# A mixture of experts in 32-row groups: capacity by rank instead of one capacity for all

### Which function is being tuned?

```python
grp = jnp.argmax(grp_logits, axis=-1)                     # one of 4 groups
top_logit, top_idx = lax.top_k(exp_logits, TOP_K)         # 2 of its 8 experts
weights = p_grp * jax.nn.softmax(top_logit, axis=-1)
expert_id = (grp[:, None] * EXPERTS_PER_GROUP + top_idx).reshape(-1)
...
def expert_block(args):                                   # rows of one expert
    xb, e = args
    return (jax.nn.silu(xb @ w_gate[e]) * (xb @ w_up[e])) @ w_down[e]
```

```
layer 0: 33 34 42 32 55 27 51 64 47 114 55 49 55 37 101 120 33 25 38 35 32 27 27 51 33 48 69 60 36 25 35 46
layer 1: 17 14 8 28 30 15 34 16 31 32 22 34 27 22 37 19 38 75 47 40 44 84 97 79 19 7 18 11 22 18 8 31
```

### Which lines change?

Experts are ranked on the chip by the rows that they hold, and the capacity follows the rank. Experts 0, 1 and 2 keep ranks 0 to 2 and 96 rows (their weights are on the way before the counts are known). The other 29 get ranks 3 to 31, most rows first. In layer 0 ranks 3 to 6 get 4 groups of 32 rows, 7 to 12 three, 13 to 27 two, 28 to 31 one; in layer 1 rank 3 gets 4 groups, 4 to 7 three, 8 to 20 two, 21 to 31 one. `experts` runs ranks 0, 1, 2, 31, 3, 30, 4, ... and reads each expert's number from the new table `ids` into a register of SP before it starts the loads. Loops, waits, gathers and stores count the groups of each turn. `y_rows` has 128 rows for each expert, and all of it is set to zero, in four DMAs that wait for one another. `route` gets the operations that rank, look up each row's rank and capacity, and invert the ranking; `lane_hot` has 128 lanes instead of 96. The core of the diff:

```diff
+E = 32
+FIXED = 3
+PITCH = P
+GROUPS_OF = {6: (7, 13, 28), 4: (4, 8, 21)}
+
+
+def groups_of(nt, rank):
+
+    return CAP // ROWS if rank < FIXED else 1 + sum(rank < limit for limit in GROUPS_OF[nt])
+
+
+def turns_of_experts():
+
+    light, heavy = list(range(E - 1, FIXED - 1, -1)), list(range(FIXED, E))
+    order = [r for pair in zip(light, heavy) for r in pair]
+    return list(range(FIXED)) + order[:E - FIXED]
 
 
 def scan_constants():
...
-        self.y_rows = nc.dram_tensor("y_rows", [E * CAP + blocks_beyond(NTA) * ROWS, D], F32, kind="Internal").ap()
+        self.y_rows = nc.dram_tensor("y_rows", [E * PITCH + blocks_beyond(NTA) * ROWS, D], F32, kind="Internal").ap()
...
@@ gmlp, on POOL @@
-                beyond = core.y_rows[E * CAP:, :].rearrange("r (q c) -> (r q) c", c=HALF // 2).rearrange("(n p) c -> p n c", p=P)
-                pool.dma_start(beyond, zeros[:, :].unsqueeze(1).to_broadcast([P, beyond.shape[1], HALF // 2])).then_inc(y_cleared, 16)
-                pool.wait_ge(y_cleared, 16)
+                cleared = core.y_rows.rearrange("r (q c) -> (r q) c", c=HALF // 2).rearrange("(n p) c -> p n c", p=P)
+                for part in range(4):
+                    here = slice(part * cleared.shape[1] // 4, (part + 1) * cleared.shape[1] // 4)
+                    pool.dma_start(cleared[:, here, :], zeros[:, :].unsqueeze(1).to_broadcast([P, here.stop - here.start, HALF // 2])).then_inc(y_cleared, 16)
+                    pool.wait_ge(y_cleared, 16 * (part + 1))
...
@@ route @@
+                extra, whole, shift, key, rank, cap = (count[:, n, :] for n in range(6))
+                by_key = lambda n: key.unsqueeze(n).to_broadcast([P, E, E])
+                do(dve.scalar_tensor_tensor(key, held_by, float(E), core.c("tie"), ALU.mult, ALU.add))
+                do(dve.tensor_tensor(ahead[:, :, :], by_key(1), by_key(2), ALU.is_gt))
+                do(dve.tensor_reduce(rank, ahead[:, :, :], AX, ALU.add))
+                limits = core.c(f"from{nt}").unsqueeze(1).to_broadcast([P, E, len(GROUPS_OF[nt])])
+                do(dve.tensor_tensor(above[:, :, :], rank.unsqueeze(2).to_broadcast([P, E, len(GROUPS_OF[nt])]), limits, ALU.is_lt))
+                do(dve.tensor_reduce(cap, above[:, :, :], AX, ALU.add))
+                do(dve.scalar_tensor_tensor(cap, cap, float(ROWS), core.c("least"), ALU.mult, ALU.add))
+                do(dve.tensor_tensor(pos[:, :, :], pos[:, :, :], cap.unsqueeze(1).to_broadcast([P, nt + 1, E]), ALU.subtract))
+                dve.tensor_tensor(over_cap[:, :, :], held_by.unsqueeze(2).to_broadcast([P, E, more]), steps[:, 0:more].unsqueeze(1).to_broadcast([P, E, more]), ALU.is_gt)
+                dve.tensor_tensor(work[:, :, :, :], pos[:, 0:nt, :].unsqueeze(1).to_broadcast([P, 2, nt, E]), one_hot[:, :, :, :], ALU.mult)
+                hot = one_hot[:, :, :, :].rearrange("p a t e -> p (a t) e")
+                for n, of in enumerate((rank, cap)):
+                    last = dve.tensor_tensor(both_of[:, n, :, :], hot, of.unsqueeze(1).to_broadcast([P, 2 * nt, E]), ALU.mult)
+                do(last)
...
+                its_rank, its_cap = looked[:, 0, :], looked[:, 1, :]
                 dve.tensor_reduce(extra, over_cap[:, :, :], AX, ALU.add)
+                dve.tensor_reduce(looked[:, :, :], both_of[:, :, :, :], AX, ALU.add)
...
-                do(dve.scalar_tensor_tensor(shift, shift, float(E - 1), iota[:, 0:E], ALU.add, ALU.subtract))
-                dve.scalar_tensor_tensor(row, first, float(ROWS - CAP), row, ALU.mult, ALU.add)
+                do(dve.scalar_tensor_tensor(shift, shift, float(E - 1), rank, ALU.add, ALU.subtract))
+                dve.scalar_tensor_tensor(got, first, -1.0, its_cap, ALU.mult, ALU.mult)
+                do(dve.scalar_tensor_tensor(row, first, float(ROWS), row, ALU.mult, ALU.add))
+                do(dve.tensor_tensor(row, row, its_cap, ALU.add))
+                do(dve.tensor_tensor(row, row, got, ALU.add))
...
-                dve.tensor_tensor(lane_hot[:, :, :], iota[:, 0:CAP].unsqueeze(1).to_broadcast([P, 2 * nt, CAP]), row.unsqueeze(2).to_broadcast([P, 2 * nt, CAP]), ALU.is_equal)
+                dve.tensor_tensor(lane_hot[:, :, :], iota.unsqueeze(1).to_broadcast([P, 2 * nt, P]), row.unsqueeze(2).to_broadcast([P, 2 * nt, P]), ALU.is_equal)
...
-                do(dve.tensor_tensor(got, blk, flat(choice[:, :, :]), ALU.add))
+                do(dve.tensor_tensor(got, blk, its_rank, ALU.add))
...
+                do(dve.tensor_tensor(ahead[:, :, :], rank.unsqueeze(1).to_broadcast([P, E, E]), iota[:, 0:E].unsqueeze(2).to_broadcast([P, E, E]), ALU.is_equal))
                 dve.tensor_tensor(owner[:, :, :], whole.unsqueeze(1).to_broadcast([P, nbb + 1, E]), iota[:, 0:nbb + 1].unsqueeze(2).to_broadcast([P, nbb + 1, E]), ALU.is_le)
+                do(dve.tensor_tensor(ahead[:, :, :], ahead[:, :, :], iota[:, 0:E].unsqueeze(1).to_broadcast([P, E, E]), ALU.mult))
...
+                dve.tensor_reduce(key, ahead[:, :, :], AX, ALU.add)
+                do(dve.scalar_tensor_tensor(row, got, float(PITCH), row, ALU.mult, ALU.add))
+                dve.tensor_copy(ids[:, :], key)
...
                 dve.wait_ge(tabled, 1)
-                dve.tensor_copy(index[:, :], core.ps[0:CAP, 2, 0:nb])
+                dve.tensor_copy(index[:, :], core.ps[:, 2, 0:nb])
...
@@ experts @@
+    ORDER, MOST, QUARTERS = turns_of_experts(), PITCH // ROWS, P // ROWS
+    N = [groups_of(nt, rank) for rank in ORDER]
+    DONE = [sum(N[:e]) for e in range(E + 1)]
+    HIGHS = [sum(n > 2 for n in N[:e]) for e in range(E + 1)]
+    SUMMED = [e + HIGHS[e] for e in range(E + 1)]
...
         with nc.Block() as block:
             @block.sync
             def _(sp):
                 for e in range(2, E):
-                    r = e % 2
                     if e > 2:
-                        sp.wait_ge(gu_sum, GROUPS * (e - 2))
-                        sp.dma_start(wgu[e % 3][:, 0, :, :], gate_src[e]).then_inc(gu_in[e % 3], 16)
-                        sp.dma_start(wgu[e % 3][:, 1, :, :], up_src[e]).then_inc(gu_in[e % 3], 16)
-                    sp.wait_ge(y_sum, 2 * (e - 1))
-                    sp.dma_start(wd[:, r, :, :], down_src[e]).then_inc(down_in[r], 16)
+                        mine = sp.value_load(ids[0:1, ORDER[e]:ORDER[e] + 1], min_val=0, max_val=E - 1)
+                        of = lambda src: src[bass.ds(mine, 1)].rearrange("a p k f -> p (a k) f")
+                        sp.wait_ge(gu_sum, DONE[e - 2])
+                        sp.dma_start(wgu[e % 3][:, 0, :, :], of(gate_src)).then_inc(gu_in[e % 3], 16)
+                        sp.dma_start(wgu[e % 3][:, 1, :, :], of(up_src)).then_inc(gu_in[e % 3], 16)
+                    sp.wait_ge(y_sum, SUMMED[e - 1])
+                    sp.dma_start(wd[:, e % 2, :, :], of(down_src) if e > 2 else down_src[e]).then_inc(down_in[e % 2], 16)
                 first = sp.value_load(beyond[0:1, 1:2], min_val=0, max_val=E - 1)
...
                 def gather(e):
-                    pool.indirect_dma_start(xs[:, e % 2, :], None, h_rows, bass.IndirectOffsetOnAxis(ap=index[0:CAP, e:e + 1].bitcast(U32), axis=0)).then_inc(x_in[e % 2], 16)
+                    n = N[e] * ROWS
+                    pool.indirect_dma_start(xs[0:n, e % 2, :], None, h_rows,
+                                            bass.IndirectOffsetOnAxis(ap=index[0:n, ORDER[e]:ORDER[e] + 1].bitcast(U32), axis=0)).then_inc(x_in[e % 2], 16)
 
...
-                    gate_up(e, 2)
-                    turn_h(e, 1)
+                    if N[e] > 1:
+                        gate_up(e, 1)
+                    for g in range(2, N[e]):
+                        turn_h(e, g - 2)
+                        gate_up(e, g)
+                    if N[e] > 1:
+                        turn_h(e, N[e] - 2)
                     if e + 1 < E:
                         turn_x(e + 1)
-                    turn_h(e, 2)
-                    pe.wait_ge(down_in[r], 16 * (e // 2 + 1))
-                    for g in range(GROUPS):
+                    turn_h(e, N[e] - 1)
+                    pe.wait_ge(down_in[e % 2], 16 * (e // 2 + 1))
+                    for g in range(N[e]):
                         down(e, g)
...
+                    if N[e] > 2:
+                        act.wait_ge(y_sum, SUMMED[e] + 2)
+                        if e >= 2:
+                            act.wait_ge(y_stored[e % 2], 16 * QUARTERS * (e // 2))
+                        act.activation(ys[:, e % 2, 2:N[e], :].rearrange("p g c -> p (g c)"), ps[:, Y + 1, 0:(N[e] - 2) * DQ], ACT.Copy).then_inc(y_high, 1)
+                        act.wait_ge(y_high, HIGHS[e] + 1)
                     act.wait_ge(y_low, e + 1)
-                    act.wait_ge(y_high, e + 1)
                     for j in range(QUARTERS):
-                        act.dma_start(y_blocks[e, j], ys[strip(j), e % 2, :, :]).then_inc(y_stored[e % 2], 16)
```

(1 more changed line is left out.)

147 lines of the change are left out of this document (79 added, 68 removed).

### What does the profiler show before the change?

How to read it: one execution, slowest core, us unless ns; L and a number is a source line. 1 busy time by engine, 2 the same in 40 slices (tenths; PEclk the granted TensorE clock), 3 DMA queues, 4 the chain that set the end, 5 groups by cost and what they waited for, 6 DMA issues and landing times. The chain is left out here.

```text
span 4211.0 us, 105423 instructions
## 1 busy us (share of the span) xinstructions
PE 3577.6 (85%) x46778; PEld 2203.0 (52%) x46778; DVE 1214.7 (29%) x2963; ACT 812.1 (19%) x1959; POOL 412.6 (10%) x460
## 2 busy tenths in 40 slices
PE   4999997999996189877878887779999947999997
PEld 2445544555554145556666667345555523465564
DVE  2132115111111422044444554531111122052263
ACT  1011001100000101044444443010000001152152
POOL 0000000000000100043333342000000000000000
PEclk7999998999998699968888999789999978999998
DMA  7841115899998721200000001259999963211110
GB/s 277 298 171 40 55 40 215 323 392 386 383 382 316 218 84 47 76 19 11 18 18 18 19 19 50 83 203 372 390 383 379 383 259 98 90 41 40 52 41 26
DMA packets 332531, 707.13 MB, mean 168 GB/s; under 512 B 39933, under 2 KB 88029, under 8 KB 331580
## 3 DMA queue, kind: packets, MB, share of 16 engines
q1 hardware_dynamic: 281444, 613.54, 39.6%
q0 software_dynamic: 13248, 46.44, 3.4%
q10 hardware_dynamic: 37400, 40.52, 2.7%
HBM read 648.14 MB, written 52.31 MB: 166 GB/s over the span
## 5 line engine op out<-in xcount | busy, mean ns | idle before, releaser
L921 PE MATMUL banks<-w_gate_up,x_turned 128*32 128x256 f32 x12288 | 697.3, 383 | 32.5 <-DMA w_gate_up<-in_moe_w_up_dram 31.1
L921 PEld LDWEIGHTS banks<-w_gate_up,x_turned 128*32 128x32 f32 x12288 | 405.0, 111 | 292.4 <-issue 45.8
L939 PE MATMUL banks<-w_down_ring,hidden_turned 128*32 128x256 f32 x6144 | 344.8, 380 | 0.0
L1002 DVE TENSOR_TENSOR hidden<-silu_gate,banks 128x128 f32<-128x128 f32 x192 | 55.3, 288 | 766.4 <-ACT silu_gate L976 766.4
L939 PEld LDWEIGHTS banks<-w_down_ring,hidden_turned 128*32 128x32 f32 x6144 | 193.3, 110 | 128.4
L891 POOL DMA_INDIRECT x_rows<-h_rows,cell_index x64 | 58.0, 907 | 1847.6 <-PE banks L913 990.3
L357 PE MATMUL banks<-const_cols 128*128 128x512 f32 (+1 forms) x178 | 87.8, 632 | 166.2 <-PEq L42 166.2
L471 PE MATMUL banks<-gmlp_weights,h_turned_gmlp 128*128 128x512 f32 x384 | 173.9, 608 | 13.7 <-DMA gmlp_weights<-in_ga_w_in_dram 13.7
L976 ACT ACTIVATE silu_gate<-banks 128x128 f32<-128x128 f32 x192 | 53.2, 277 | 670.5 <-PE banks L921 670.5
L2166 POOL TENSOR_TENSOR l_quarters<-l_rows,scan_masks 128x256 f32<-128x256 f32 x240 | 146.1, 643 | 248.7 <-ACT l_rows L2080 248.7
L1391 PE MATMUL banks<-mixed,proj_weights 128*128 128x384 f32 x512 | 165.4, 486 | 1.2 <-ACT gate_lora_rest L1326 1.2
(11 more groups left out here) (462 smaller groups left out, 5362.9 us busy)
## 6 DMA issues: line engine op xcount, KB each, us to landing
w_gate_up<-in_moe_w_gate_dram SPq DMA_DIRECT2D x70, 2048.0 KB, 20.6
w_gate_up<-in_moe_w_up_dram SPq DMA_DIRECT2D x70, 2048.0 KB, 24.5
w_down_ring<-in_moe_w_down_dram SPq DMA_DIRECT2D x70, 2048.0 KB, 16.9
u_channels<-in_ada_w_dram SPq DMA_DIRECT2D x40, 1024.0 KB, 7.1
y_rows<-y_out_rows ACTq DMA_DIRECT2D x256, 96.0 KB, 6.1
gmlp_weights<-in_ga_w_in_dram SPq DMA_DIRECT2D x8, 2048.0 KB, 8.7
ab_weights<-in_ab_w_in_dram SPq DMA_DIRECT2D x6, 2048.0 KB, 8.9
ada_first<-in_ada_w_dram SPq DMA_DIRECT2D x2, 4096.0 KB, 17.7
```

The source lines that it names most:

```text
L921: last = pe.matmul(ps[strip(j), GU + g, 0:2 * FQ].rearrange("p (a c) -> p a c", a=2), xT[:, e % 2, k, strip(g)], wgu[e % 3][:, :, k, j * F ...
L939: last = pe.matmul(ps[strip(j), Y + g // 2, (g % 2) * DQ:(g % 2 + 1) * DQ], hT[:, g, strip(k)], wd[:, e % 2, k, j * DQ:(j + 1) * DQ], star ...
L1002: dve.tensor_tensor(h[:, g, :], sg[:, g, :], ps[:, GU + g, FQ:2 * FQ], ALU.mult).then_inc(h_ready, 1)
```

### What were the times without the change?

| | |
|---|---|
| median of 3 runs | 4220.58 us (4218.75 to 4223.73) |
| span of the profiled execution, first to last instruction | 4211.0 us |
| outside the span (median less span) | 9.6 us |
| PE busy (matmul) | 3577.6 us, 85% |
| DVE, ACT, POOL busy | 29%, 19%, 10% |
| moved by DMA | 707.13 MB |
| weight loads of the two mixtures | 70 of gate, 70 of up, 70 of down, 2048 KB each |

### What was predicted before the run?

DMA was taken to bound the expert stages, with PE only 5% below. Blocks -80.4, stages -66, `route` +20 and zeroing +8 gave -118 us on 4220.6, so 4102 us, range 4070 to 4172.

### Did it help?

Change in run time: -1.7%.

| | before | after |
|---|---|---|
| median | 4219.68 us (4218.75 to 4223.73, 4 runs) | 4148.37 us (4142.30 to 4154.54, 4 runs) |
| span of the profiled execution | 4211.0 us | 4149.5 us |

The ratio is 0.9833, 95% interval [0.9815, 0.9851]: 71 us faster. The forecast was 4102 us, 118 us faster, with a range of 4070 to 4172. The time lies within that range; the gain is 46 us smaller than forecast.

What follows compares the result with a forecast made beforehand.

Steps and rivals of the forecast that it cites:

- The main case: Whole kernel: 118 us faster, 4102 us, by itself spanning 4075 to 4142; chance 0.75.
- the stages gain nothing: Rival for the expert stages: SP's 64 us exposed, or DMA some 6% slower; 4168 us, chance 0.10.
- What bounds the kernel: Expert stages: DMA is the limit, PE only 5% below, so fewer matmuls alone buy little.
- 307 of PE's pace: Rival for the expert stages: PE was the limit, so 53 groups x 5.8 = 307 us go; 3861 us, chance 0.02.
- Step 1: Groups: 77 in layer 0 and 62 in layer 1, from 96 each; no block beyond should run.
- Step 2: Blocks beyond, after the last `down`: four vanish, each still costing a 0.5 us skip; 80.4 us saved.
- Step 3: Expert stages: DMA stays the limit at 386 GB/s, 0.87 us a group; 66 us saved (54 to 77).
- Step 4: `route`: added DVE operations lie on the path, priced by element; +20 us (18 to 24).
- Step 5: Zeroing `y_rows` during the mixer: three more parts cost 0 to 26 us, a third taken; +8 us.
- Step 6: SP's register loads in the expert turns: nothing while SP issues ahead; 64 us without that cover.
- The clock's fall: Rival for the experts: PE's clock falls at every wait for weights, kernel slower, 4358 us; chance of slower 0.06.
- The turning point of 8.7 us a group: Expert stages: PE pace from which the lower clock decides, half of all matmuls at the lower level; chance near it 0.03.

Runs made afterwards that it cites:

- rank_order: The changed kernel with ranks taken in order, heavy first, instead of light and heavy in turn; expert stages 577.6 and 553.3 us.
- g3: The changed kernel with three groups for every rank, as much work as the kernel before; expert stages 588.4 and 588.3 us.
- late_parity: `late_zero` with 252 and 384 bytes of padding, giving buffers their remainders of 512 bytes from before the change; 4082.74 us, ratio 0.9701 to the kernel before.
- g1: The changed kernel with one group for every rank from 3 on, leftover rows going to blocks beyond; expert stages 528.9 and 527.3 us, whole 4986.48 us.
- late_zero: The changed kernel with all four zeroing DMAs waiting until the mixer's modulation weights are used up; 4123.11 us, ratio 0.9791 to the kernel before.
- static: The changed kernel with expert weights fetched by fixed addresses in memory order instead of by register and rank; expert stages 571.4 and 556.4 us.
- throttle: The changed kernel with SP asking for an expert's gate weights only once the previous expert's gate and up landed; expert stages 569.3 and 555.6 us.

### Why was the prediction right, and where its sum was not?

The time lies in the range because the range had been widened to take in a rival. The main case by itself was to span 4075 to 4142 us, and 4148 lies outside it, 20 us from "the stages gain nothing" (4168) and 46 from the forecast. The terms for the blocks, the stages and the zeroing all missed towards slower, so nothing cancelled.

- **What bounds the kernel** was read rightly. DMA stays the limit in both stages (share 1.03 or 1.04 in every window of them above but those of `rank_order`), and the 53 groups fewer took 30 us off the stages and not the 307 of PE's pace.
- **Step 1** is right: no block beyond ran.
- **Step 2**, 80.4 forecast, 70.5 found. The price of a skip was good: 42 skips leave 29.9 us and 26 leave 22.8, 0.44 a skip. The fixed part was missed. It is 11 us in each layer now (29.9 - 42 x 0.44); before, 6.4 us lay between the last `down` and the first block. I had 4 by the same fit of two layers. Of the 5 us more in each layer 4.5 are the landing of the last stores: by their packets they are through 8.1 us behind the last `down` in both layers, where before it was 3.6 and 3.5. Beside them run loads of SP's queue, the fetch for a first block, which end with them at 1347.77 us in layer 0; before, that queue was through at 1318.78, 2.5 us behind the last `down`. So "the 42 skips (21 us) cover them" is what failed here as far as the packets tell, since the skips begin behind the stores; that the fetch is what holds the stores up was not tried.
- **Step 3**, 66 forecast, 30.5 found: the step that failed is "at 386 GB/s". The rate of the kernel before was taken over as a property of the transfers, and it was one of where the buffers lie. `g3` gives the size, 11.4 + 8.1 us lost at 96 groups; `late_parity`, with the old remainders, gives the stages without the loss, 553.3 and 539.1, where "about 552 and 540" was forecast (at 389 and 391 GB/s, somewhat above the old 386). The price of a group, its landing ahead of the last expert and the two groups behind it were thus sized well: 0.88 and 0.89 us a group by `g3` and `g1`, for 0.87. The middle of 0.68 and 1.07 was taken because no row spoke for either, so that it hit is luck. The loss is larger at 77 and 62 groups (17 and 18 us, mean of four against `late_parity`) than at 96, which fits that PE's own pace, 96 x 5.8 = 557 us, stood close behind DMA there; a part of it is that `late_parity` moves more than the old 386.
- **Step 4**, 20 forecast, 20.8 found. The price by element held for the added operations shown above. What I left out is 2.7 us from `index` to the first gate.
- **Step 5**, 8 forecast, 18.4 found, inside the 0 to 26. The picture was right (half the rate to the zeroing, the streamed weights late), the third that I took was too little: the three added parts cost 18.4 of the 26 us. And the part that was there already was not free: 8.4 us. No row of before shows that; its trace has 3.7 us of waits of PE for the streamed weights, where the changed kernel has 13.4 and `late_zero` none.
- **Step 6** is right, by `static`.
- **The rivals.** "The stages gain nothing" came nearest: its second reason, that DMA moves some per cent less a second, is what happened, at 2.3% for the 6% it needed. The clock's fall was there, 0.92 and 0.86: gate and up took 563.7 us for 8896 matmuls, 63.4 ns each, where 697.3 for 12288 is 56.7. That is 59 us of PE, nearly all beneath waits for weights; `g1` at 0.73 shows the cover. The turning point of 8.7 us a group was not near: gate, up and `down` took 818.8 us in all, 5.9 a group.
- **Two figures** of the prediction are off without moving its forecast: the two stages of before add up to 1157 us, not 1154, and 391 GB/s for 386 is worth 14 us of 1085, not 8.

The last expert's gate and up in layer 0 take 8.38 us at a granted clock of 0.84, behind a wait of 4.46 us (8.51 behind 4.45 in layer 1), where 7.11 is the pace at full clock and was the time of the expert before it, behind a wait of 2.05 us. The Trainium skill, "TensorE: Matmul & The Clock Gate", HAM oscillation, tells of short bursts parted by waits for DMA that start at the low clock; the two bursts agree with it, and the outcome that the prediction drew from it, "slower", did not come. Where DMA sets the end the lower clock costs nothing; in these two bursts, behind the last weights, it lies open, with 1.3 and 1.4 us.

The figure of about 358 GB/s for one core from the Trainium skill, "DMA: Bandwidth & Descriptors", Specifications, is passed again: 389 and 391 GB/s over windows of 505 and 491 us.

### What carries over to other kernels?

A rate read from a trace belongs to the program that it was read from, buffer addresses included: an edit that adds constants moves every buffer behind them, and where DMA is the limit it is worth trying the old remainders again before one looks for the loss in the edit itself. Running the new code with the old amount of work (`g3`) separates what the smaller work brings from what the new code costs, and nothing else here did so as cheaply. And work that "only takes what is free" of DMA should be put where DMA is free: the same zeroing cost 26.8 us under the streamed weights that it does not cost when it starts 220 us later.

### What did the runs show of the hardware that I had not expected?

- Where a buffer begins within a partition is worth 3% of a saturated DMA: 378 to 389 and 380 to 391 GB/s by 636 bytes of padding, 386 to 376 by 32 bytes. The packets of the weights show which buffer it is, 86.1 to 87.9 ns at a multiple of 256 and 88.5 to 90.7 elsewhere.
- Loads that SP asks for later move as much as loads that wait in a full queue (`throttle`: 376 and 379 GB/s, with 202 us of issuing for 463), and loads by a register's number as much as loads by fixed addresses (stages of 569.7 and 571.4 us).
- A large store to memory takes its part of DMA from the loads beside it: 17.8 MB of zeros and 24.0 MB of SP's loads went through between 60 and 170 us of the changed kernel, at 40.7% and 57.0% of the engines' time.
